# Experts picked exactly twice by a core: found on the chip and gathered once

## The edit

Each pick of tiles 8 to 31 (3072, "entries") gets a number, 8192 + 128 * tile's place + partition. For each tile, one-hot matrices of the first key and of the second key (this one weighted once by the pick's number and once by its gate) are multiplied on TensorE and summed over the 24 tiles to a table [128 x 256] in PSUM: for each expert, the sum of the numbers and the sum of the gates of its picks. One-hots of tiles 8 to 15 are made by VectorE between `pick(0)` and `pick(1)`; of tiles 16 to 31 the first key's by ScalarE (Abs, then Relu of 1 - x), the second key's by VectorE. The table is copied to SBUF, and a second matmul for each tile, with the first key's one-hot transposed, followed by a VectorE operation with a sum, reads each pick's entry back. Where an expert was picked exactly twice, the sum less the pick's own number is its partner's. The pick with the higher number is skipped if it lies in tiles 10 to 31 and the lower one in one of 14 "owner" tiles (8, 9, 11, 12, 14, ... 26, 27): its row index is pushed out of bounds, and the gather moves nothing for it. The owner tile has a second `dot`, against its partner's token's h1 (brought in by four matmuls, one on each row group), a gelu over two columns, and a `mixing` block with the partner's part added by VectorE.

Order on the engines: the gathers of tiles 0 to 9 wait for `pick(0)` as before, those of tile 10 and later now wait for the whole search; VectorE does the dots of tiles 0 to 3 ahead of the reading of the table, and the rest behind it. h1 spread over heads is copied from PSUM to SBUF (`h1_rows`). Slot 14 of the ring, unused by the gathers, holds one-hots and the unneeded output of the owners' first dots.

```diff
+KEPT, FIRST_OWNER, LAST_OWNER, PERIOD = 10, 8, 27, 3
+ENTRIES = tuple(range(FIRST_OWNER, TILES))
+OWNERS = tuple(g for g in ENTRIES if g <= LAST_OWNER and (g - FIRST_OWNER) % PERIOD < PERIOD - 1)
+UNSKIPPED_DOTS = 4
...
+                pool.indirect_dma_start(o, None, source, bass.IndirectOffsetOnAxis(ap=index, axis=0),
+                                        bounds_check=pieces * N_KEYS * N_KEYS - 1, oob_is_err=False).then_inc(done, 16)
             for g in range(LATE[0]):
-                if g % TOPK == 0:
-                    pool.wait_ge(rows_ready, g // TOPK + 1)
+                if g == 0:
+                    pool.wait_ge(rows_ready, 1)
+                elif g == KEPT:
+                    pool.wait_ge(rows_ready, 2)
                 wait_pair_free(pool, g)
...
+            def add_to_table(n):
+                pe.wait_ge(key1_made[batch], n + 1 - batch * FIRST_BATCH)
+                pe.wait_ge(key2_made, 2 * (n + 1))
+                mm(ps[2][:, 0:2 * N_KEYS], key1(n), key2_places[n % 4], start=n == 0, stop=n == N_ENTRIES - 1
+                   ).then_inc(tabled, 1)
+                nc.tensor.transpose(ps[4 + group % 4][:, (n % 4) * P:(n % 4 + 1) * P], key1(n), ident
+                                    ).then_inc(key1_turned, 1)
+            def look_up(n):
+                if n >= 2:
+                    pe.wait_ge(lookup_read, n - 1)
+                width = 2 * N_KEYS if ENTRIES[n] in OWNERS else N_KEYS
+                mm(ps[2 + n % 2][:, 0:width], key1T(n), table[:, 0:width], start=True, stop=True
+                   ).then_inc(looked_up, 1)
...
+            def spread_partner_h1(i):
+                for j in range(J):
+                    last = mm(ps[4 + j][:, :], token_rowsT(i)[rows_of(j), :], h1_rows[rows_of(j), j * 512:(j + 1) * 512],
+                              start=True, stop=True)
+                last.then_inc(partner_h1_ready, 1)
...
             softmax_gate(1)
+            for n in range(FIRST_BATCH, N_ENTRIES):
+                nc.scalar.activation(key_distance[:, i % 2, :], iota, ACT.Abs, scale=-1.0, bias=key[:, 0, g:g + 1]
+                                     ).then_inc(key_distant, 1)
+                act.wait_ge(key_distant, i + 1)
+                nc.scalar.activation(key1(n), key_distance[:, i % 2, :], ACT.Relu, scale=-1.0, bias=ones[:, 0:1]
+                                     ).then_inc(key1_made[1], 1)
+            for group in range(FIRST_BATCH // 4, N_ENTRIES // 4):
+                copy_key1T(group)
+            act.wait_ge(tabled, N_ENTRIES)
+            nc.scalar.copy(table, ps[2][:, 0:2 * N_KEYS]).then_inc(table_copied, 1)
...
+            for g in range(UNSKIPPED_DOTS):
+                weigh(g)
+            for n, g in enumerate(ENTRIES):
+                dve.wait_ge(looked_up, n + 1)
+                sums = ((id_sum, 0), (gate_sum, N_KEYS)) if g in OWNERS else ((id_sum, 0),)
+                for total, lo in sums:
+                    ins = nc.vector.scalar_tensor_tensor(out=key_distance[:, 2 * (n % 2) + lo // N_KEYS, :], in0=iota,
+                                                         scalar=key[:, 1, g:g + 1],
+                                                         in1=ps[2 + n % 2][:, lo:lo + N_KEYS], op0=ALU.is_equal,
+                                                         op1=ALU.mult, accum_out=total[:, g:g + 1])
...
+            link(tt(skipped[:, :], skipped[:, :], paired[:, :], ALU.mult))
+            link(stt(out=row_f[:, KEPT:], in0=skipped[:, KEPT:], scalar=float(N_KEYS * N_KEYS), in1=row_f[:, KEPT:],
+                     op0=ALU.mult, op1=ALU.add))
+            nc.vector.tensor_copy(rows[:, KEPT:], row_f[:, KEPT:]).then_inc(rows_ready, 1)
...
+            for g in range(UNSKIPPED_DOTS, TILES):
+                weigh(g)
+                if g - 1 in OWNERS:
+                    stt(out=mixing[:, g - 1, :], in0=gate_rows[:, OWNERS.index(g - 1), :],
+                        scalar=acted[:, g - 1, 1:2], in1=mixing[:, g - 1, :], op0=ALU.mult, op1=ALU.add
+                        ).then_inc(mixing_joined, 1)
+                if g in OWNERS:
+                    weigh_for_partner(g)
```

More of the change, by code:

```diff
@@ L27 @@
 U32 = mybir.dt.uint32
+I32 = mybir.dt.int32
 P = 128
@@ L182, in build @@
         bhl, bhlf = sb("bhl", [P, 2, TOPK], U32), sb("bhlf", [P, 2, TOPK])
[L183 to L186, removed]
+        key = sb("key", [P, 2, TILES])
+        row_f, rows, late_rows = sb("row_f", [P, TILES]), sb("rows", [P, TILES], U32), sb("late_rows", [P, 6], U32)
+        gate, gsum = sb("gate", [P, TILES]), sb("gsum", [P, 4])
+        dot, acted = sb("dot", [P, TILES, 2]), sb("acted", [P, TILES, 2])
+        count_i, count = sb("count_i", [P, N_KEYS + TILES], I32), sb("count", [P, N_KEYS + TILES])
+        id_sum, gate_sum, partner = sb("id_sum", [P, TILES]), sb("gate_sum", [P, TILES]), sb("partner", [P, TILES])
+        lower, higher, paired = sb("lower", [P, TILES]), sb("higher", [P, TILES]), sb("paired", [P, TILES])
+        skipped, keep, owned = sb("skipped", [P, TILES]), sb("keep", [P, TILES]), sb("owned", [P, TILES])
+        partner_i, partner_token = sb("partner_i", [P, TILES], U32), sb("partner_token", [P, TILES])
         def reuse(buffer, *shapes):
@@ L200, in build @@
         hot, cand2, pq = reuse(ckvT, (2, TOPK, TOPK), (TOPK * TOPK,), (2 * D_HALF,))
-        h1T, = reuse(qpT, (J, P))
+        h1T, gate_rows = reuse(qpT, (J, P), (N_OWNERS, T))
+        key_distance, = reuse(own_h, (4, N_KEYS))
+        key2_places = ([prob[:, n * 2 * N_KEYS:(n + 1) * 2 * N_KEYS] for n in range(2)]
+                       + [square[:, n * 2 * N_KEYS:(n + 1) * 2 * N_KEYS] for n in range(2)])
+        table = tap[:, :, :].rearrange("p c t -> p (c t)")
+        h1_rows = rows_sb[:, 0:D]
+        key1T_places = ([ckv[:, t, :] for t in range(3)] + [qp[:, n * 512:(n + 1) * 512] for n in range(2)]
+                        + [rows_sb[:, D:D + 512]])
+        iota, mine = count[:, 0:N_KEYS], count[:, N_KEYS:N_KEYS + TILES]
         row_chunks, row_blocks = square[0:ROW_PARTS, :], ckv[0:ROW_PARTS, :, :].rearrange("p t n -> p (t n)")
@@ L215, in build @@
         ps = [psum[:, b * 512:(b + 1) * 512] for b in range(8)]
-        h1_rows = psum[:, 4 * 512:8 * 512]
+        partner_h1 = psum[:, 4 * 512:8 * 512]
         out_rows = psum[:, QUARTER_W:QUARTER_W + W]
@@ L264, in build @@
         most_done = sem("most_done")
+        counted, count_ready, h1_copied = sem("counted"), sem("count_ready"), sem("h1_copied")
+        keys_ready, key_distant, key2_made = sem("keys_ready"), sem("key_distant"), sem("key2_made")
+        key1_made = {batch: sem(f"key1_made{batch}") for batch in range(BATCHES)}
+        tabled, key1_turned, key1T_copied = sem("tabled"), sem("key1_turned"), sem("key1T_copied")
+        table_copied, looked_up, lookup_read = sem("table_copied"), sem("looked_up"), sem("lookup_read")
+        token_rows_ready, token_rows_turned = sem("token_rows_ready"), sem("token_rows_turned")
+        token_rowsT_copied, mixing_joined = sem("token_rowsT_copied"), sem("mixing_joined")
+        partner_h1_ready = sem("partner_h1_ready")
         out_ready, stored = sem("out_ready"), sem("stored")
@@ L339, in _, with number @@
                                   ).then_inc(blocks_made, 1)
-            def gather(o, table, index, done):
-                pool.indirect_dma_start(o, None, table, bass.IndirectOffsetOnAxis(ap=index, axis=0)).then_inc(done, 16)
+            def number(tiles, first):
+                lo, step, n = N_KEYS + tiles[0], tiles[1] - tiles[0], len(tiles)
+                nc.gpsimd.iota(count_i[:, lo:lo + step * (n - 1) + 1:step], [[P, n]], base=int(ID0) + P * first,
+                               channel_multiplier=1).then_inc(counted, 1)
@@ new lines, in _ @@
+            nc.gpsimd.iota(count_i[:, :], [[1, N_KEYS + TILES]], base=0, channel_multiplier=0).then_inc(counted, 1)
+            pool.wait_ge(counted, 1)
+            number(OWNERS[0:2], 0)
+            number(OWNERS[2::2], 2)
+            number(OWNERS[3::2], 2 + len(OWNERS[2::2]))
+            number(tuple(range(FIRST_OWNER + 2, LAST_OWNER + 2, PERIOD)), N_OWNERS)
+            number(tuple(range(LAST_OWNER + 2, TILES)), N_ENTRIES - (TILES - LAST_OWNER - 2))
+            pool.wait_ge(counted, 6)
@@ L347, in _ @@
                 wait_pair_free(pool, g)
[L348 to L352, removed]
+                gather(pair(g), 1, rows[:, g:g + 1], gathered[g % PAIRS])
             for i, g in enumerate(LATE):
                 wait_pair_free(pool, g)
-                gather(slot("u", g), half_rows, late_rows[:, i:i + 1], late_u_landed[i])
@@ L690, in v_part, with turn_token_rows @@
                 return slot("v", g).rearrange("p (q j n) -> p j q n", q=4, j=J)[:, j, lo:lo + n]
-            for g in range(TILES - 1):
-                pe.wait_ge(mixing_ready, g + 1)
+            def turn_token_rows():
+                pe.wait_ge(token_rows_ready, 2)
+                for i in range(N_OWNERS):
+                    group = i // 4
```

(133 more changed lines are left out.)

73 lines of the change are left out of this document (67 added, 6 removed).

## The computation

```
L, D_MODEL, PEER_HEADS, N_KEYS, PEER_TOPK = 272, 2048, 8, 128, 16      # float32 throughout
h = layer_norm(ALPHA * h + mixed, ln1_g, ln1_b)                         # attention and convolution are behind this
def block(xb):                                                          # xb: tokens x 2048
    q = (xb @ w_query).reshape(PEER_BLOCK, PEER_HEADS, 2, 128)
    s = einsum('thcd,ckd->thck', q, sub_keys)
    top_s, top_i = top_k(s, 16)
    best_s, best_c = top_k(top_s[:, :, 0, :, None] + top_s[:, :, 1, None, :], 16)   # over 256 sums
    idx = i1 * N_KEYS + i2                                              # 16 of 16384 experts per token and head
    g = softmax(best_s)
    u = expert_u[idx]                                                   # one row of 2048 for each pick
    a = gelu(einsum('thkd,td->thk', u, xb))
    return einsum('thk,thkd->td', g * a, expert_v[idx])
h = layer_norm(ALPHA * h + f, ln2_g, ln2_b)
```

## Where the time went without the edit

| | |
|---|---|
| median of 3 runs | 436.35 us (435.65 to 437.17) |
| profiled execution, its own time | 436.26 us |
| its span, slowest core (1); all cores | 434.5 us; 431.5 to 434.5 us |
| busy: PE, PE weight load, DVE, ACT, POOL | 265.5, 114.0, 138.9, 51.1, 35.2 us |
| read from HBM | 142.99 MB, 330 GB/s over the span |
| of it the gathers (queue q0) | 67.11 MB |
| granted TensorE clock, from 300 us on | 0.50 |
| DVE `dot` operation, x32 | 72.9 us busy, 2287 ns each, 96.6 us idle ahead of them |
| gather of a tile, from issue to landing | 37.2 us median |

### Profiler output for the unedited kernel

How to read it: one execution, slowest core, us unless ns; L and a number is a source line. 1 busy time by engine, 2 the same in 40 slices (tenths; PEclk the granted TensorE clock), 3 DMA queues, 4 the chain that set the end, 5 groups by cost and what they waited for, 6 DMA issues and landing times.

```text
span 434.5 us, 4062 instructions; the slowest of 8 cores (431.5 to 434.5 us)
## 1 busy us (share of the span) xinstructions
PE 265.5 (61%) x1720; PEld 114.0 (26%) x1720; DVE 138.9 (32%) x265; ACT 51.1 (12%) x134; POOL 35.2 (8%) x41
## 2 busy tenths in 40 slices
PE   2999999999978899964842525333223313332254
PEld 1344444444334654231310201111001100110022
DVE  5433000000541401030350597324443344234453
ACT  1532000000412300000100021000000000000011
POOL 1000000000000000000031003110111111114000
PEclk9999999999979857986775558555555555555558
DMA  8999999999999999999999999999999999999991
GB/s 236 331 333 340 335 342 339 341 341 326 339 341 343 343 342 330 332 318 338 336 344 349 344 346 347 342 348 350 344 338 335 350 335 344 336 342 358 337 329 64
DMA packets 16241, 143.50 MB, mean 330 GB/s; under 512 B 1836, under 2 KB 2220, under 8 KB 4048
## 3 DMA queue, kind: packets, MB, share of 16 engines
q1 hardware_dynamic: 10832, 75.77, 51.8%
q0 software_dynamic: 5056, 67.11, 44.7%
q10 hardware_dynamic: 336, 0.37, 0.4%
HBM read 142.99 MB, written 0.26 MB: 330 GB/s over the span
## 4 chain that ended last, share of the span: by engine, by line
DMA 42%; PE 40%; DVE 8%; SPq 3%; issue 3%; ACT 1%; POOL 1%; POOLq 0%; DVEq 0%; ACTq 0%
DMA ring<-in_peer_uv,rows 24%; DMA ring<-in_w_pq 9%; DMA ring<-in_peer_uv,late_rows 8%; PE psum L414 7%; PE psum L422 7%; PE psum L381 4%; SPq L328 3%; PE psum L595 3%; DVE ring L1135 3%; PE psum L404 3%; PE psum L581 3%; PE psum L465 2%; PE psum L439 2%; DMA square<-in_rows 2%; PE psum L699 1%
## 5 line engine op out<-in xcount | busy, mean ns | idle before, releaser
L699 PE MATMUL psum<-ring,hT 128*32 128x384 f32 x248 | 44.8, 814 | 120.2 <-ACT hT L840 119.9
L1135 DVE SCALAR_TENSOR_TENSOR ring<-ring,psum 128x2048 f32<-128x2048 f32 x32 | 72.9, 2287 | 96.6 <-DMA ring<-in_peer_uv,rows 95.4
L342 POOL DMA_INDIRECT ring<-in_peer_uv,rows x30 | 28.3, 942 | 345.8 <-DVE rows L1114 217.9
L699 PEld LDWEIGHTS psum<-ring,hT 128*32 128x32 f32 x248 | 6.1, 137 | 133.6 <-ACT hT L840 133.6
L648 PE MATMUL psum<-ring,qpT 128*32 128x256 f32 x256 | 24.9, 535 | 22.5 <-DMA ring<-in_w_pq 21.7
L422 PE MATMUL psum<-ring,hT 128*128 128x512 f32 x64 | 34.9, 626 | 0.0
L414 PE MATMUL psum<-ring,hT 128*64 128x512 f32 x128 | 31.0, 629 | 0.0
L836 ACT ACTIVATE acted<-dot 128x1 f32<-128x1 f32 x32 | 6.5, 203 | 155.2 <-DVE ring L1135 155.2
L976 DVE COPY qp<-psum 128x512 f32<-128x512 f32 x1 | 0.7, 692 | 71.0 <-PE psum L439 71.0
L381 PE MATMUL psum<-square,ckv 36*128 36x512 f32 (+1 forms) x18 | 15.3, 1044 | 8.1 <-DMA square<-in_rows 8.1
L701 PE MATMUL psum<-ring,hT 128*32 128x128 f32 x248 | 19.4, 405 | 0.0
(11 more groups left out here) (207 smaller groups left out, 248.9 us busy)
## 6 DMA issues: line engine op xcount, KB each, us to landing
ring<-in_w_ch SPq DMA_DIRECT2D x16, 1024.0 KB, 20.8
ring<-in_w_wo SPq DMA_DIRECT2D x16, 1024.0 KB, 24.1
ring<-in_w_pq SPq DMA_DIRECT2D x16, 1024.0 KB, 30.0
ring<-in_w_b SPq DMA_DIRECT2D x8, 1024.0 KB, 17.4
ring<-in_w_kvq SPq DMA_DIRECT2D x8, 960.0 KB, 19.2
ring<-in_w_uq SPq DMA_DIRECT2D x3, 768.0 KB, 14.1
ring<-in_x_all SPq DMA_DIRECT2D x2, 1024.0 KB, 9.5
ring<-in_w_uk SPq DMA_DIRECT2D x2, 1024.0 KB, 12.9
```

The source lines that it names most:

```text
L342: pool.indirect_dma_start(o, None, table, bass.IndirectOffsetOnAxis(ap=index, axis=0)).then_inc(done, 16)
L699: mm(out_most[rows_of(j), :], mixing[:, g, :], v_part(g, j, 0, 3), start=False, stop=False)
L1135: nc.vector.scalar_tensor_tensor(out=slot("u", g), in0=slot("u", g), scalar=1.0, in1=h1_rows, op0=ALU.mult, op1=ALU.mult, accum_out=dot[:, ...
```

## Expected

The prediction took the DMA engines to bound the stage: 436.35 us less 7.5 us for skipped rows, plus 1 us for small gaps in the supply, with the added work hidden, gave 430.0 us, range 425.5 to 435.5.

## On the chip

Run time stayed within half a per cent, up by 0.42%.

The changed kernel takes 438.58 us (median of 15 runs, 436.52 to 441.11) beside 436.91 us for the kernel before in the same rounds: ratio 1.0042, 95% interval 1.0025 to 1.0059, so about 1.8 us slower. All ratios in this document are taken against the kernel before on the same chip at the same time, since its own median differs by chip.

What follows compares the result with a forecast made beforehand.

Steps and rivals of the forecast that it cites:

- 1 us for likely small gaps in the supply: Allowance in the sum for times when the DMA engines would have no rows to move: 1 us added.
- The DMA engines bound the stage.: Stage where the change acts: DMA engines busy 0.99 at about 340 GB/s, TensorE and VectorE 6 to 8 us in 20.
- the 14 second dots (32 us) hide: Owner tiles: each second dot adds 2.3 us on VectorE where 6 us pass per tile, so no time is added.
- I estimate 170 to 260 skipped rows, likeliest 210.: Gathers of the stage: rows of 16 KB no longer moved, 0.048 us each, 10 us for 210 rows.
- The rows left aren't even over the 16 DMA engines ... I count 7.5 us.: Gathers: a tile waits for the fullest engine and the slowest core skips fewer, so 10 us of saving counts as 7.5 us.
- What is added must hide: Search and second dots: their work must fit behind the gathers' transfers, leaving the DMA engines supplied.
- Supply without the search lasts until tile 9 lands at 293: Gathers up to tile 9 don't wait for the search and keep the DMA engines supplied until 293 us.
- Rows for tile 10 come at about 287, 6 us early: End of the search: tile 10's row indices ready at about 287 us, 6 us before tile 9 lands.
- The look-ups: Reading the table back on TensorE and VectorE: 24 look-ups take some 13 us, the chain behind them 3 us.
- Gather 7 needs tile 0 used, about 269 ...: also just in time.: Early gathers: gather 7 can go once tile 0 is used, about 269 us, before tile 6 lands at 274.8.
- The prediction's slower case: Look-ups at 1.2 us an entry leave the DMA queue empty for 10 us or more: about 440 us; slower had chance 0.11.
- Its other branch: Alternative way to end slower: dropped rows still cost their slot, about 440 us; slower as a whole had chance 0.11.

## Review

### Why the prediction was wrong

430.0 us (425.5 to 435.5) was predicted for the changed kernel, with 0.82 for faster; it took 438.58 us, 1.0042 times the kernel before. The main cause: finding the duplicates kept VectorE from freeing ring pairs and the gathers of tile 10 and later from being issued, so the DMA engines missed 3.5 to 9.8 us of work, by core, between 255 and 325 us. The same kernel with every row gathered took 446.37 us, 1.0225 times the kernel before or +9.8 us, and the span of each core grew by its own missing DMA time within 3.0 us; dropping 220 randomly placed rows with no search gave 0.9819 or -7.9 us; together +1.9 us, beside +1.8 measured.

The term that was mis-sized is the "1 us for likely small gaps in the supply": it was 9.8 us. The saving, forecast as 7.5 us, was 7.9 us alone.

- **"The DMA engines bound the stage."** Right: the DMA engines' busy share was 0.99 before. That the 14 second dots (32 us) hide was right too: with them cut to one column the kernel was no faster (1.0079).
- **"I estimate 170 to 260 skipped rows, likeliest 210."** Right: 220 on the slowest core (67.11 less 63.51 MB), 201 to 244 by core. That the slowest core skips fewer than the mean was not so: the mean is 221.
- **"The rows left aren't even over the 16 DMA engines ... I count 7.5 us."** Right in size and in its main reason: 220 rows dropped alone were worth 7.9 us at random places, 224 evenly placed ones 10.2 us, and 220 on fixed partitions, where the DMA share showed 5 of 16 engines at work to the end, 2.7 us.
- **"What is added must hide", "Supply without the search lasts until tile 9 lands at 293", "Rows for tile 10 come at about 287, 6 us early".** This step failed: what was added didn't hide. Its terms were each a little short, on the slowest core. The four early dots ended at 274.8 us and not 271, since VectorE's one-hots, some of which waited for the table's matmuls, ended at 265.9. The look-ups took 16.6 us and not 13: VectorE's 38 operations at 0.27 us make 10.3, and it waited for TensorE's matmuls for another 4.9 us in total. So the row indices were ready at 294.4 us, 7.4 us later than forecast, when tile 9 had all but landed (the DMA share was 0.16 from 293 to 294). From there to tile 10's first packet another 2.5 us passed, which the sum had left out, and the queue stood nearly empty for about 4 us.

  The second hole was not in the sum at all: the supply behind tile 10. Each further gather needs a ring pair, each pair a dot, and VectorE did none from 274.8 to 298.1 us. The gather of tile 11 was issued at 304.5 us, 9.3 us after that of tile 10, each tile being worth about 6 us of transfer: no 16 KB packet started from 302.1 to 307.4 us. The prediction asked when the indices of tile 10 would be ready, and not when the buffer of tile 11 would be free.

  Both holes come from one delay: tile 11's first packet came 13.0 us after the indices, so with the indices at 287, as forecast, it would by estimate have come at 300, 1 us after tile 10 landed in the kernel before. The sum left the second hole out, yet by its own times that hole would have been no larger than the 1 us it allowed; it had no room for the 7.4 us.
- **"Gather 7 needs tile 0 used, about 269 ...: also just in time."** Half right: that gather was issued at 267.5 us on core 5, but at 272.3 on core 7, where the DMA share was 0.77 from 273 to 276. On core 7 tile 0's dot ran from 265.9 to 268.2 us, behind the one-hots on VectorE, and its gelu followed only at 269.8: it stands on ScalarE behind 32 one-hot operations (0.73 us a pair), the copies of the table and an activation table load:

```profile
264.57 0.38 ACT L980 ACTIVATE own_h<-count,key 128x128 f32<-128x128 f32 x1
264.98 0.40 ACT L983 ACTIVATE ring<-own_h,ones 128x128 f32<-128x128 f32 x1
...
268.12 0.38 ACT L988 COPY tap<-psum 128x256 f32<-128x256 f32 x1
268.52 1.28 ACT L1000 ACT_TABLE_LOAD   x1
269.81 0.20 ACT L1000 ACTIVATE acted<-dot 128x1 f32<-128x1 f32 x1
```

  The Trainium skill, page "ScalarE: Activation LUTs", section "What ACT_TABLE_LOAD costs", gives about 1283 ns for the load; the trace agrees with 1.28 us. When the search was moved four tiles later and the reading of the table behind eight dots, 134 rows were skipped and this early hole was what stayed, on the three slowest cores (DMA shares of 0.42, 0.64 and 0.78 from 270 to 280 us). The kernel came only to 0.9980 of the kernel before (interval 0.9946 to 1.0015); that the early hole is what held it back is argued from these shares, and no run takes that hole alone away.
- **The other side.** The prediction's slower case named an empty DMA queue of 10 us or more, from look-ups at 1.2 us an entry, and 440 us. The empty queue and the time were near what came; the look-ups took 0.69 us an entry, and the holes came from the sum of small delays and from the missing dots. Its other branch, dropped rows that still cost their slot, fell: dropping alone saved up to 10.2 us. A chance of 0.11 was too little for a margin of 6 us in 40 us of added serial work, little of which had been timed in this kernel.
- **The spread of the cores.** The metric is the slowest core, and a hole differs by core: spans of 427.8 to 437.7 us where they had been 431.5 to 434.5 us. In these two profiled executions the means of the eight are 433.0 and 433.2 us, so the average core breaks even, and the slowest pays. Over the 15 runs of the changed kernel the slowest core lay 4.3 us above the mean of the eight, beside 1.2 to 1.4 us in runs of the kernel before; which core is slowest changes from run to run.

### What to carry to other kernels

Where gathers bound the time through a ring of buffers, work put on the engine that frees the buffers stops the gathers as surely as late indices do: lay out when each gather can be issued (indices, and buffer free), tile by tile, until the backlog is gone. Bytes left out of a transfer are worth less the less evenly they lie over the DMA engines, so where they lie counts as well as how many there are. Measure the saving alone and the cost alone: here 7.9 and 9.8 us, two large terms that a time of +1.8 us hides.

### What the runs showed of the hardware

- **Dropped rows cost next to nothing, and the deal to the engines fits one fixed by the partition.** An indirect DMA with rows out of bounds moved 16 KB less for each and kept a packet of 4 bytes that took 9 ns (576 such packets in the gathers of the kernel before, 819 in those of the changed one); 224 evenly placed rows, 10.7 us at 0.048 us each, saved 10.2 us. 11 rows on partitions 0, 12, ..., 120 of each tile let eleven engines end early and left five (share 0.31 to 0.32). The Trainium skill, page "DMA: Bandwidth & Descriptors", section "The descriptor swizzle", states for a plain transfer of 128 partitions that an engine takes two groups of four neighbouring partitions; by that rule these rows touch eleven engines and leave five, and the trace agrees. Blocks of eight partitions would leave five as well. The run with one row in every eight partitions leans to the page's rule: by it that pattern takes 12 rows from eight engines and 16 from the other eight, by blocks of eight 14 from each. On core 7 its share fell over four microseconds (0.70, 0.56, 0.51, 0.26), in the kernel before over three (0.82, 0.37, 0.13).
- **Fewer DMA engines run faster each.** With 5 of 16 at work on every core they moved 134 GB/s a core, 27 GB/s each, beside 344 GB/s, 22 each, with all of them; a packet of 16 KB took 611 ns instead of 755 ns on average, one of 8 KB 309 instead of 383. By estimate this is part of why unevenly placed drops lost less than a count of rows on the fullest engine said: over the 11 us with five engines, such a rate does some 2.7 us more work than the usual one, and 2.7 us were saved where that count said none.
- **A gather's issue got longer.** On GpSimd it took 0.94 us in most cases and 1.1 us at most before; with the bounds and a busier VectorE 0.99 us and up to 3.0 us (39.6 us for 30 instead of 28.3). With the bounds alone, in the three runs that drop rows without a search, the mean was 0.995 us. What lengthens single ones to 2 or 3 us was not tried.
